# Long convolution's norm statistics multiplied within the attention's last heads, all taps staying in the attention; half of the output weight loaded there

**Profiler page.** One profiled execution on the slowest core, in us unless ns is written; L12 is line 12 of the kernel. 1 busy time (PEld: TensorE's weight loads), 2 busy tenths in 40 slices (PEclk: granted clock), 3 DMA queues, 4 the chain that ended last, 5 costly groups with the idle time before them and its releaser, 6 DMA issues.

```text
span 3166.6 us, 50031 instructions
## 1 busy us (share of the span) xinstructions
PE 2946.7 (93%) x21634; PEld 1852.5 (59%) x21634; DVE 1102.6 (35%) x1948; ACT 737.7 (23%) x1393; POOL 383.6 (12%) x497
## 2 busy tenths in 40 slices
PE   6999987899999898996988888999999999999998
PEld 3655555555545464553433335888865568678887
DVE  4124755111111344742322224222334463232232
ACT  3113751000000223630000003222223362222232
POOL 2022620222221211501000000000000000000000
PEclk9998998999999998997999999999999999999999
DMA  9930044899999610049999994212321202232130
GB/s 377 368 134 1 0 159 199 336 410 411 406 412 405 260 56 0 1 168 387 423 422 423 423 422 169 106 56 78 115 70 54 80 8 80 80 113 88 46 146 27
DMA packets 138512, 627.05 MB, mean 198 GB/s; under 512 B 12640, under 2 KB 19872, under 8 KB 83008
## 3 DMA queue, kind: packets, MB, share of 16 engines
q1 hardware_dynamic: 122064, 577.67, 45.5%
q0 software_dynamic: 16240, 46.27, 4.3%
HBM read 607.45 MB, written 16.45 MB: 197 GB/s over the span
## 4 chain that ended last, share of the span: by engine, by line
PE 42%; DMA 11%; DVE 2%; ACT 1%; issue 1%; SPq 0%; POOL 0%; DVEq 0%; ACTq 0%; POOLq 0%
PE bank L975 20%; DMA slots<-in_w_up_dram 10%; PE bank L1555 8%; PE bank L1743 4%; PE bank L1432 3%; PE bank L1659 3%; PE bank L1299 2%; PE bank L1676 1%; PE bank L1453 1%; PE bank L1687 0%; PE bank L1482 0%; PE bank L1677 0%; SPq L926 0%; PE bank L1076 0%; PE bank L1077 0%
## 5 line engine op out<-in xcount | busy, mean ns | idle before, releaser
L1432 PE MATMUL bank<-slots,HT 128*32 128x256 f32 x8192 | 477.2, 383 | 53.6 <-DMA slots<-in_w_gate_dram 26.6
L1432 PEld LDWEIGHTS bank<-slots,HT 128*32 128x32 f32 x8192 | 265.1, 111 | 269.9 <-issue 64.9
L975 PE MATMUL bank<-hT_high,chunk_high 128*128 128x512 f32 (+2 forms) x736 | 285.7, 388 | 6.2 <-DVE hT_low L2531 6.2
L975 PE MATMUL bank<-hT_high,low_slots 128*128 128x512 f32 (+2 forms) x736 | 287.7, 391 | 0.0
L975 PE MATMUL bank<-hT_low,chunk_high 128*128 128x512 f32 (+2 forms) x736 | 286.1, 389 | 0.0
L2125 ACT ACTIVATE arena<-bank 128x512 f32<-128x512 f32 x32 | 19.1, 597 | 756.8 <-PE bank L1432 435.0
L975 PE MATMUL bank<-slots,HT 128*128 128x512 f32 (+4 forms) x544 | 178.3, 487 | 1.4 <-ACT done_mark L2381 1.4
L2904 DVE TENSOR_TENSOR arena<-bank,arena 128x512 f32<-128x512 f32 x32 | 22.1, 692 | 439.9 <-ACT arena L2125 439.9
L975 PEld LDWEIGHTS bank<-hT_high,chunk_high 128*128 128x128 f32 x736 | 139.5, 190 | 36.6 <-DVE hT_low L2531 6.4
L975 PEld LDWEIGHTS bank<-hT_low,chunk_high 128*128 128x128 f32 x736 | 139.2, 189 | 32.1 <-issue 0.2
L975 PEld LDWEIGHTS bank<-hT_high,low_slots 128*128 128x128 f32 x736 | 139.0, 189 | 29.5
(11 more groups left out here) (462 smaller groups left out, 4828.8 us busy)
## 6 DMA issues: line engine op xcount, KB each, us to landing
slots<-in_w_gate_dram SPq DMA_DIRECT2D x128, 1024.0 KB, 19.8
slots<-in_w_up_dram SPq DMA_DIRECT2D x128, 1024.0 KB, 21.7
arena<-in_w_down_dram SPq DMA_DIRECT2D x80, 1024.0 KB, 24.4
arena<-in_ada_w_dram SPq DMA_DIRECT2D x48, 1024.0 KB, 9.0
X<-in_w_down_dram SPq DMA_DIRECT2D x32, 1024.0 KB, 17.8
slots<-in_w_in_dram SPq DMA_DIRECT2D x15, 2048.0 KB, 8.5
slots<-in_ffn_w_gate_dram SPq DMA_DIRECT2D x10, 2048.0 KB, 7.8
slots<-in_ffn_w_up_dram SPq DMA_DIRECT2D x10, 2048.0 KB, 8.1
```

The costliest lines, as they stand in the source:

```text
L975: mm = pe.matmul(out_, lhsT, rhs, start=(n == 0), stop=(n == len(pairs) - 1))
L1432: mm = pe.matmul(bank[32 * j:32 * j + 32, 2 + n, 256 * g:256 * g + 256], xT[:, 64 * k + 32 * g:64 * k + 32 * g + 32], columns(w[:, c, :], ...
```

**Timings so far.**

| what | us |
|---|---|
| median of three timed runs | 3186.76 |
| the profiled execution | 3168.38 |
| its span | 3166.6 |
| attention of layer 0, first to last product of its steps | 295.3 to 427.3 |
| first instruction of TensorE in layer 0's conv_out | 432.67 |
| attention of layer 1, its last product ends | 1354.34 |
| first instruction of TensorE in layer 1's conv_out | 1360.25 |

**Computes.**

```python
def conformer_conv(a, g, w, bias, ln_g, ln_b):
    u = a * jax.nn.sigmoid(g)
    u = dwconv(u, w) + bias                      # 31 taps
    return jax.nn.silu(layer_norm(u, ln_g, ln_b))
...
    ya = short_conv_mixer(a_b, a_c, a_h, conv_a)
    yb = conformer_conv(b_v, b_g, conv_b, conv_b_bias, cln_g, cln_b)
    yc = window_attention(...)
    yd = global_attention(...)
    x_new = x + g1 * (jnp.concatenate([ya, yb, yc, yd], axis=-1) @ w_out)
```

**Change tried.** All taps stay in the attention (two tables of numbers that could move some into the stage before are zero). What is different:

- ScalarE makes all products that are left at step 0 of the last main group, in one go, behind the exponentials of that step and the outcome of the group before. The buffers for products lie elsewhere and are still four. The sum of the convolution (`conv_sum`) lies elsewhere as well.
- TensorE multiplies the mean behind `mix` of step 1 of that group and the mean of the squares behind `mix` of step 4, into banks 4 and 5. The first waits for all taps of GpSimd (`tap_added`) and VectorE (`conv_summed`), the second for the squares.
- VectorE subtracts the mean within the attention; ScalarE squares behind the exponentials of step 3.
- `conv_out` begins with the products of the short convolution's rows; on ScalarE the root comes directly behind the first two casts.
- The queries of the global attention now lie in the first of the two slots, those of the window attention's last group in the second. SyncE loads the first unit of the output weight when the scores of all groups but the last (the last two in layer 0) are multiplied, and waits for the attention's end only before the second unit.

```diff
@@ SyncE
                 if stage.name == "attend":
                     attended = stage.at("mixed", stage.signals["mixed"])
-                if stage.name == "w_out":
-                    sp.wait_ge(sem["mixed"], attended)
+                    groups = stage.facts["groups"]
+                    ahead = 2 if stage.layer == 0 else 1
+                    first_scored = stage.at("score_full", sum(len(one.parts) for group in groups[:-ahead] for one in group.steps))
                 for j, (make, (b, use)) in enumerate(stage.units):
                     unit = stage.first_unit + j
+                    if stage.name == "w_out" and j == 0:
+                        sp.wait_ge(sem["score_full"], first_scored)
+                    if stage.name == "w_out" and j == 1:
+                        sp.wait_ge(sem["mixed"], attended)
...
@@ TensorE, attend
+                def conv_mean(n):
+
+                    if n == 0:
+                        pe.wait_ge(sem["shift_done"], st.at("shift_done", len(groups)))
+                        pe.wait_ge(sem["conv_summed"], st.at("conv_summed", 1))
+                        pe.wait_ge(sem["tap_added"], st.at("tap_added", st.signals["tap_added"]))
+                        source = conv_sum
+                    else:
+                        pe.wait_ge(sem["squared"], st.at("squared", 2))
+                        pe.wait_ge(sem["free4"], at_bank(st, 4, 0))
+                        source = u_sq
+                    parts = [(0, SEQ)] + ([(SEQ, NTOK)] if st.layer == 0 else [])
+                    for q, (lo, hi) in enumerate(parts):
+                        product(bank[:, 4 + q, 0:hi - lo], [(mean_of[:, :], source[:, c, lo:hi]) for c in range(2)],
+                                sem["full4"] if q == len(parts) - 1 else None)
...
                         mix(one)
+                        if group is groups[-ahead] and n in CONV_MEANS:
+                            conv_mean(CONV_MEANS.index(n))
@@ TensorE, conv_out
-                mean(0, [HT[:, 2, :], HT[:, 3, :]])
                 for i in range(2):
                     project_part(out_stage, i, 0, OUT_WHOLE)
...
-                pe.wait_ge(sem["squared"], st.at("squared", 2))
-                mean(1, [u_sq[:, 0, :], u_sq[:, 1, :]])
@@ ScalarE, attend
+                        if group is groups[-ahead] and n == 0:
+                            for _ in ready_taps:
+                                pass
+                        if group is groups[-ahead] and n == CONV_SQUARES:
+                            for c in range(2):
+                                if c == 0:
+                                    act.wait_ge(sem["centered"], st.at("centered", 1))
+                                else:
+                                    act.wait_ge(sem["free4"], at_bank(st, 4, 0))
+                                act.activation(u_sq[:, c, 0:tokens], conv_sum[:, c, 0:tokens], ACT.Square).then_inc(sem["squared"], 1)
                         done += len(one.parts)
...
-                for _ in ready_taps:
-                    pass
                 take_outcome(groups[-1])
@@ VectorE, attend
-                    tap_some(5 if units else 12)
-                tap_some(3 * TAPS_B)
+                    if group is not groups[-ahead]:
+                        tap_some(l, 5)
+                        continue
+                    tap_some(l, 3 * TAPS_B)
+                    step.wait_for(0)
+                    dve.memset(done_mark[:, 1:2], 0.0).then_inc(sem["conv_summed"], 1)
+                    dve.wait_ge(sem["full4"], at_bank(st, 4, 0))
+                    for c in range(2):
+                        dve.tensor_tensor(conv_sum[:, c, 0:tokens], conv_sum[:, c, 0:tokens], flat_bank[:, 4 * BANK:4 * BANK + tokens],
+                                          ALU.subtract).then_inc(sem["free4" if c else "centered"], 1)
                 outcome(groups[-1])
```

More of the change, by code:

```diff
@@ L596, in Q_ext @@
         def Q_ext(layer):
-            return mixer_slots(layer)[:, 0:2 * HEADS * NTOK].rearrange("p (a h n) -> p a h n", a=2, h=HEADS)
+            flat = mixer_slots(layer)[:, 0:2 * HEADS * NTOK].rearrange("p (a h n) -> p a h n", a=2, h=HEADS)
+            return [flat[:, 1 - kind, :, :] for kind in range(2)]
         def sink_rows(layer, turn):
@@ L1224, in scores @@
                         near = group.kind == 0 and one.kt < ST
[L1225 removed]
+                        mm = pe.matmul(bank[:, b, 0:one.hi - one.lo], keys, q_ext[group.kind][0:HD + 1, group.heads + j, one.lo:one.hi],
                                        start=True, stop=not near)
@@ L1901, in conv_in, with made_taps @@
                         high_columns(st, c + IN_RING[st.layer])
+            def made_taps(st):
+                made = 0
+                for part, (lo, hi) in enumerate([(0, SEQ)] + ([(SEQ, NTOK)] if st.layer == 0 else [])):
+                    for k in range(TAPS_B):
+                        if made >= 4:
+                            act.wait_ge(sem["tap_added"], st.at("tap_added", made - 3))
+                        at_k = part * (SEQ + 2 * PAD_B) + k
+                        act.activation(products[made % 4][:, 0:hi - lo], conv_b_in[:, 0, at_k:at_k + hi - lo], ACT.Copy,
+                                       scale=conv_b_w[:, st.layer, 0, k:k + 1]).then_inc(sem["tap_made"], 1)
+                        made += 1
+                        yield
             def qkv(st):
@@ L1954, in attend @@
                 q_ext = Q_ext(st.layer)
+                tokens = NTOK if st.layer == 0 else SEQ
                 def take_shift(group):
@@ L2595, in _, with taps, tap_some @@
             raw_sink, minus_ones = small[:, 32:32 + HEADS], small[:, 36:36 + ST]
+            def taps(l, chunk, part):
+                lo, hi = (0, SEQ) if part == 0 else (SEQ, NTOK)
+                start = part * (SEQ + 2 * PAD_B)
+                dst = conv_sum[:, chunk, lo:hi]
+                for k in range(TAPS_B):
+                    v, w = conv_b_in[:, chunk, start + k:start + k + hi - lo], conv_b_w[:, l, chunk, k:k + 1]
+                    if k == 0:
+                        bias = conv_vec[:, 0, l, chunk:chunk + 1].broadcast_to([P, hi - lo])
+                        yield lambda: step.later(dve.scalar_tensor_tensor(dst, v, w, bias, ALU.mult, ALU.add))
+                    else:
+                        yield lambda: (step.wait_for(1 if l == 0 else 0),
+                                       step.later(dve.scalar_tensor_tensor(dst, v, w, dst, ALU.mult, ALU.add)))
+            def tap_some(l, many):
+                for tap in itertools.islice(taps_left["dve", l], many):
+                    tap()
             def qkv(st):
                 l = st.layer
+                taps_left["dve", l] = itertools.chain.from_iterable(zip(*([taps(0, 1, 0), taps(0, 1, 1)] if l == 0 else [taps(1, 1, 0)])))
                 dve.memset(minus_ones, -1.0)
@@ L2683, in maximum @@
                     ins.then_inc(sem["neg_max"], 1)
-                def taps(chunk, part):
-                    lo, hi = (0, SEQ) if part == 0 else (SEQ, NTOK)
-                    start = part * (SEQ + 2 * PAD_B)
-                    dst = HT[:, 2 + chunk, lo:hi]
-                    for k in range(TAPS_B):
-                        v, w = conv_b_in[:, chunk, start + k:start + k + hi - lo], conv_b_w[:, l, chunk, k:k + 1]
-                        if k == 0:
-                            bias = conv_vec[:, 0, l, chunk:chunk + 1].broadcast_to([P, hi - lo])
-                            yield lambda: step.later(dve.scalar_tensor_tensor(dst, v, w, bias, ALU.mult, ALU.add))
-                        else:
-                            yield lambda: (step.wait_for(1 if l == 0 else 0),
-                                           step.later(dve.scalar_tensor_tensor(dst, v, w, dst, ALU.mult, ALU.add)))
-                def tap_some(many):
-                    for tap in itertools.islice(ready_taps, many):
-                        tap()
                 def outcome(group):
@@ L3362, in attend, with add_taps @@
                         step(pool.tensor_tensor(dst, dst, conv_a_gate[:, c, lo:hi], ALU.mult))
[L3363 to L3371 removed]
+                add_taps(st, sum(ACT_TAPS[l]), TAPS_B * len(parts))
+            def add_taps(st, first, last):
+                l = st.layer
+                for n in range(first, min(last, st.signals["tap_added"])):
+                    part, k = n // TAPS_B, n % TAPS_B
+                    lo, hi = (0, SEQ) if part == 0 else (SEQ, NTOK)
+                    dst = conv_sum[:, 0, lo:hi]
+                    pool.wait_ge(sem["tap_made"], st.at("tap_made", n + 1))
+                    if k:
+                        pool.wait_ge(sem["tap_added"], st.at("tap_added", n))
+                    other = dst if k else conv_vec[:, 0, l, 0:1].broadcast_to([P, hi - lo])
+                    pool.tensor_tensor(dst, other, products[n % 4][:, 0:hi - lo], ALU.add).then_inc(sem["tap_added"], 1)
             def residual_rows(t):
@@ L3381, in qkv @@
```

(4 more changed lines are left out.)

102 lines of the change are left out of this document (38 added, 64 removed).

**Effect.** The edit cost 0.61% of the run time.

Five runs of the changed kernel take 3205.91 us in the median (3203.64 to 3210.45), the kernel before beside them 3186.76 us (3182.03 to 3191.39). The ratio is 1.0061, interval 1.0045 to 1.0078: slower by 19.15 us, where 17.6 were forecast. Measured a second time, the same code took 3202.13 us beside 3184.81 (ratio 1.0049, 1.0033 to 1.0065).

What follows compares the result with a forecast made beforehand. TensorE was taken to set the pace in the attention. Layer 0's 12.9 + 2.2 + 5.0 - 4.9 = 15.2 and layer 1's 2.4 gave +17.6 us, 3204.4 us, range 3194 to 3212.

Steps and rivals of the forecast that it cites:

- The run of products: Layer 0, last main group: 21 ScalarE products in one go, held to GpSimd's 0.875 us an add, stop TensorE 12.9 us.
- half price: Rival: GpSimd follows ScalarE at 0.45 us, so TensorE's product is late by 6.4 us; total 11.1, 3198 us; chance 0.06.
- The half clock: Layer 0, behind the stop: TensorE restarts at half clock, costing 1.7 to 2.8 us, taken as 2.2.
- The means: Layer 0: two means of 2.5 us each in a stretch of the attention that TensorE fills, 5.0 us.
- The wait for the adds: Layer 0: the first mean waits for all adds, ready at 424.5, covered by the product ahead ending near 425.6.
- conv_out, layer 0: Split products start 6.8 us after conv_out's first product instead of 11.73: -4.9 us.
- the dearer rival: Clock drops again ahead of the split products, modulation rows late, slower adds: up to 7 us more, 3211; chance 0.14.
- The modulation rows: Layer 0's conv_out: rows may come late; with shared DMA engines they land earlier, 0 taken; otherwise some 2 us added.
- Layer 1: 4.7 us for both means with a 1.1 us wait, conv_out -2.3: together +2.4 us, bounds 0 to +5.
- gains nothing else: Early load of the output weight: no further gain, since no product of conv_out waited for it.
- Nothing behind gives it back: After the attention: the experts' weight stream starts later by as much, so the whole +17.6 us stays.
- the rival of an absorbed delay: Experts' weights, not TensorE, set the end of block one, so the delay is absorbed: 3176 us; chance 0.04.

Runs made afterwards that it cites:

- burst_only: Kernel before with only ScalarE's 21 products moved ahead of step 1's exponentials; means, load and conv_out unchanged: 3201.34 us, +17.8 us.
- after_again: The changed kernel itself, measured a second time: 3202.13 us, ratio 1.0049 to the kernel before.
- no_burst: Changed kernel without the 21 products and adds left for layer 0's last main group: 3185.74 us, +2.2 us on the kernel before.
- late_load: Changed kernel with both halves of the output weight loaded at the attention's end: 3203.70 us, +20.2 us on the kernel before.
- load_only: Kernel before with only the early load of the output weight's first half, queries changing places in the slots: 3183.77 us beside 3183.51.

**Why the prediction came out.**

- The run of products. 21 in a row, at 0.875 us an add and 12.9 us of stop, was the forecast; 0.86 us and 12.88 were found, and 12.80 with the burst alone. The rival "half price" took ScalarE's own pace, which the first six products alone kept.
- The half clock. The step was mis-sized: 2.2 us were taken, from falls of 3.5 to 5.5 us behind much shorter stops; 6.1 us at half speed cost 3.0 here, and 4.7 in burst_only, both above the 1.7 to 2.8 that were thought possible. (The "four products" of 1.88 us are two products in four pieces; no sum hangs on that.)
- The means. 5.0 us were taken; the second ran from 437.26 to the next product at 439.84, 2.6 us, so 5.2 for two; what the first took beyond that is in the 3.0 above. The wait for the adds stayed covered as reckoned: the first mean began at 425.63, the forecast said 425.6. TensorE shows no wait from there to 445.18, so the squares cost it nothing, as taken. 12.88 + 3.0 + 5.2 make 21.1 us; conv_out's first product stands 167.58 us behind the stage's first row, before 145.87, so 21.7 later. The other 0.6 us lie ahead of the products: the product at 404.68 was 0.9 us behind before's at 404.90 by that measure, and the last products of the attention wait 0.4 us less. The same stretch up to the sums at 390.98 took 105.3 us here, 105.5 in after_again and 104.0 in no_burst, with the same instructions, so the 0.9 is no effect of the change that these runs show.
- conv_out, layer 0. T + 6.8 and -4.9 us were forecast, T + 6.74 found; from its first product to the last output product it takes 85.47 us, before 90.53: -5.06. The eight half-clocked pieces took 6.43 us where 6.3 were reckoned, so TensorE idled 0.1 us, and the clock did not fall again there, as the dearer rival had it.
- The modulation rows. ScalarE's and VectorE's rows of conv_out, in place of the earlier trace rows:

```profile
454.37 1.28 ACT L2112 ACT_TABLE_LOAD   x1
455.67 0.90 ACT L2112 ACTIVATE arena<-bank,eps 128x768 f32<-128x768 f32 x1
...
457.54 2.36 DVE L2776 TENSOR_TENSOR low_slots<-slots,out_w_high 128x1024 fp32r<-128x1024 f32 x2 [2.28 <-ACT out_w_high L2106]
474.84 0.19 DVE L2809 COPY arena<-bank 128x32 f32<-128x32 f32 x1 [3.52 <-DMA arena<-mods_rows]
```

VectorE took the rows at T + 21.6, before at T + 26.9, and with the early load undone (late_load) at T + 26.7 from the same point of the stage, 452.7. They come 5 us sooner where 2 MB had gone ahead; in load_only VectorE takes them at 453.37 us without a wait. In the changed kernel it still waits 3.52 us for them, under TensorE's work. The Trainium skill (DMA: Bandwidth & Descriptors, Issuing engines are not separate DMA queues) says that transfers started by SyncE and by GpSimd run on the same 16 engines and interleave. These three numbers agree with it.
- Layer 1, in place of the earlier trace rows:

```profile
1378.81 1.96 PE L986 MATMUL bank<-arena,mean_of 128*128 128x512 f32 x4 [0.75 <-POOL arena L3412]
...
1398.81 6.38 PE L1329 MATMUL bank<-slots,HT 128*128 128x512 f32 x8 [5.91 <-issue]
1405.34 0.50 PE L1329 MATMUL bank<-out_w_high,out_y_high_a 128*128 128x512 f32 x1
```

A wait of 0.75 us (1.1 were taken) without a fall of the clock, and the split products at T + 6.53 (6.6); +2.36 us against +2.4.
- The early load "gains nothing else": true of the kernel before (load_only). In the changed one, whose conv_out opens with products of the weight, TensorE does wait for it once it comes late (7.87 for 5.43 us in layer 0, 7.91 for 5.91 in layer 1). Undoing it costs 3.9 us in the stages and nothing in the medians, so its price stays open.
- "Nothing behind gives it back" and the rival of an absorbed delay: the stages' +19.0 are the measured +19.2 and +17.3, so nothing is absorbed. That the experts took 18 us longer in after's trace proves nothing, as load_only shows.

So the sum of 17.6 came near by terms that are right to 0.4 us each but one, the clock, which is short by 0.8; with the 0.6 us ahead of the products that no term holds, layer 0 lost 16.65 us where 15.2 were forecast.

**What to carry to other kernels.**

When work that was spread over many steps is put in one place, price it at the pace of the slowest engine in its chain and not of the one that issues it, and look at what is queued behind it in order: here the exponentials, and through them TensorE. Spreading it out again is no cure by itself; the kernel with three products a step lost 17 us again, 8 of them at one place where unbroken adds slowed VectorE. Started earlier, into a stretch in which GpSimd was idle, the same products left the whole change at +4.5 and +3.2 us. And compare stages between two rows of the trace when executions differ by more than the change moves.

**What the runs showed of the hardware.**

- Five VectorE taps in a row, with two inputs in SBUF, took about 1.0 us longer each beside an unbroken run of GpSimd adds of 512 columns (1483 for 472 ns, 1757 for 740), while a tap by itself beside the same adds took 0.74 us.
- An idle time of 1.29 us on TensorE halved its clock in one execution and not in another; after stops of 12.88 and 12.80 us it stayed at half for 6.1 and 9.5 us.
- GpSimd's adds of 256 columns in a chain keep a pace of 0.86 to 0.88 us over 18 and 11 in a row; one add by itself shows 0.72 us in the trace.
